# Taking four one-off weight buffers earlier in each expert phase, and moving the embedding copies ahead of the first output copies

## The chip, the cores and the metric

The program runs on one core of a Trainium2 chip. The metric is the device time of one execution in microseconds (us); lower is better. The core has a tensor engine (PE), a vector engine (DVE), a scalar engine (ACT), a general engine (POOL), a queue processor (SP) that here only issues transfers, and 16 DMA engines that move data between HBM and the on-chip memory (SBUF).

## The reference

Four decoder layers run over 256 positions of width 1024, in float32. Layer i first mixes tokens (0 and 3: a gated convolution, 1: retention, 2: a spatial gating MLP), then applies a mixture of experts, then adds a gated embedding:

```
x   = layer_norm(ALPHA * x + mixer(x))
ffn = sum over the 16 experts e of combine[:, e] * ((silu(x @ w_gate[e]) * (x @ w_up[e])) @ w_down[e])
x   = layer_norm(ALPHA * x + ffn)
x   = x + sigmoid(x @ ple_w_gate + b) * (p @ ple_w_proj)
```

The router gives each position two experts. All the experts' weights are read in every layer: 16 experts x 3 matrices x 1024 x 512 floats, 96 pieces ("slots") of 128 x 2048 floats, 1024 KB each.

## The kernel before, in words

Every engine's instructions stand in program order, and the order is written out by hand. SP issues all weight transfers of a layer in one list, first in, first out; before each it waits until the buffer that it fills is free, so a transfer that must wait holds up all behind it.

**Expert phase.** Two experts are worked on together, as a pair; there are 8 pairs (numbered 0 to 7). PE consumes the 96 expert slots of a layer in the fixed order `STREAM` (line 91): pair 0's four gate and four up slots are k = 0 to 7; pair 1's gate slots are 8 to 11, its first up slots 12 and 13; pair 0's down slots are 14, 15, 17, 18; pair 1's last up slots are 16 and 19; and so on to k = 95. Each slot is 8 matmuls on line 1092 (`pair_product`), and the last of them adds 1 to the semaphore `experts_used`. Between slots PE gathers the rows of later pairs (line 1084), transposes (lines 710, 1164), and puts outputs back (line 1102). At the end of a layer's expert phase x is added (line 1142).

**Buffers.** `expert_places` (line 112) decides which of 22 SBUF places holds slot k. The first 22 slots of the issue order fill each place once (`order`). Four places are used once only, as their memory is needed for something else soon: `("spare", 0)` and `y` (their memory takes pair 0's outputs), `xg` (it takes the gathered rows of pairs 2 and 3) and `("emb", 0)` (it takes the embedding product). `once` gives each of these its k by the constants of line 96; the other 18 places, the ring, get the k that are left, in order. From k = 22 on, a slot goes to the ring place whose last slot is the oldest, and `wait_place` (line 527 on) has SP wait until `experts_used` shows that this older slot is consumed. With the constants of before, k = 22, 23, 24, ... wait for slots 0, 1, 2, 3, 4, 6, 7, 8, 9, 10, 11, 12, 13, 16, 17, 18, 20, 21, and then for k - 18.

The issue order of the places is not a matter of k: the list of places stands in `order`, and which of their transfers go out during the mixer is in `BEHIND` (line 106). The last of the first 22 are `raw` 2, `x` and `emb`, issued when the expert phase begins.

**The embedding product.** PE computes p @ ple_w_proj into PSUM banks 0 to 3 before the expert phase. In `experts` of the scalar engine (line 1503 on), pair 1's turn ends with a wait for slot `LAST_K`, the one that lies in `emb`, and four copies of the banks into `emb` (`save_embedding`). PE waits for these copies (`emb_ready`) in pair 3, where the banks are written anew. `save_y(p - 1, c, bank)` copies the down products of the pair before out of banks 6 and 7, and DVE then takes the rest (`save_y` there); PE waits for pair 0's in pair 2.

Of the kernel before, what the change touches and what calls it, by code (L numbers as in the profile page):

```python
# [92 lines left out]
ROW = {"gate": 0, "up": 4, "down": 8}  # L93


SPARE_K, EARLY_K, LATE_K, LAST_K = 14, 5, 15, 19
WHOLE = 2
QUICK = 4
MERGED = 6
# [12 lines left out]
def expert_places():  # L112

    starts, out = slot_starts(), []
    for layer in range(DEPTH):
        n = starts[layer][1]
        raw, high = [("raw", i) for i in range(RING)], [("high", i) for i in range(HIGH)]
        tail = [("high", HIGH_OF[n - 3 + i]) for i in range(3)]
        work, xg, y = [("work", i) for i in range(4)], ("xg", 1), ("y", 0)
        free = [("spare", 0), ("spare", 1), ("norm", 0), ("bias", 0)]  # L120
        dense = [raw[4], raw[5], high[0]]
        first = [[*free, *work[:3], *dense, xg, work[3], y],
                 [*free, *dense, *work[:2], xg, *work[2:], y],
                 [*free, *dense, work[0], xg, *work[1:], y]][layer % 3]
        order = [*first, raw[3], tail[0], raw[0], tail[1], raw[1], tail[2], raw[2], ("x", 0), ("emb", 0)]
        n_first = len(order)
        once = {("spare", 0): SPARE_K, xg: EARLY_K, y: LATE_K, ("emb", 0): LAST_K}
        turns = iter([k for k in range(n_first) if k not in once.values()])
        loads = [once[place] if place in once else next(turns) for place in order]
        at = dict(zip(loads, order))  # L130
        ring = [place for place in order if place not in once]
        last = {at[k]: k for k in loads if at[k] in ring}
        given_up = {high[1]: AT[4, "down", 1]}
        at_end = [*raw, high[0], *work, ("x", 0)]
        for k in range(n_first, EXPERT_SLOTS):
            free = [v for v in ring if k < given_up.get(v, EXPERT_SLOTS)]
            if k >= EXPERT_SLOTS - len(at_end):
                free = [v for v in at_end if last[v] < EXPERT_SLOTS - len(at_end)]
                free = [v for v in free if k - last[v] > 10] or [min(free, key=last.get)]
                at[k] = free[0]  # L140
            else:
                at[k] = min(free, key=last.get)
            last[at[k]] = k
        out.append(([at[i] for i in range(EXPERT_SLOTS)], loads + list(range(n_first, EXPERT_SLOTS))))
    return out
# [62 lines left out]
def build(nc, A, out):  # L208
# [9 lines left out]
    with ctx:  # L218
# [32 lines left out]
        xg = arena("xg", XT, 2, KD, SEQ)  # L251
        x_whole = xg[:, 0, :, :]
        emb = arena("emb", EMB, T, D)
# [254 lines left out]
        def quads(bank, n=4):  # L508

            return psum[:, bank, :].rearrange("p (j n) -> p j n", j=n)  # L510
# [795 lines left out]
        def _(act):  # L1306
# [186 lines left out]
            def save_embedding(L, t):  # L1493
                wait_rows(act, L, t, emb_in_psum, L + 1, starts[L][2])
                for c in range(2):
                    copy(emb[:, t, c * NB:(c + 1) * NB], psum[:, 2 * t + c, :]).then_inc(emb_ready, 1)
# [6 lines left out]
            def experts(L):  # L1503
                n_gate = starts[L][2]

                m = scratch[L % 3]

                def save_gather(Q, i, bank):
                    act.wait_ge(xg_in_psum, 16 * L + 4 * Q + i + 1)
                    copy(xg[:, Q % 2, 2 * i:2 * i + 2, :], quads(bank, 2)).then_inc(xg_ready, 1)  # L1510

                def save_hT(p):
                    act.wait_ge(ht_in_psum, PAIRS * L + p + 1)
                    copy(m.hT[:, :, :], quad(5)).then_inc(ht_ready, 1)

                def save_y(p, c, bank):
                    act.wait_ge(experts_used, expert_done(L, p, "down", 2 * c + 1))
                    for rows, t in output_parts(p):
                        copy(outputs(L, p, t)[0][rows, c * NB:(c + 1) * NB], psum[rows, bank, :]).then_inc(y_hi, 1)

                for i in range(4):
                    save_gather(0, i, (5, 6, 7, 5)[i])
                def sigmoid(p):
                    act.wait_ge(experts_used, expert_done(L, p, "gate", 3))
                    copy(m.hid, psum[:, 4, :], ACT.Sigmoid).then_inc(sig_ready, 1)

                for p in range(PAIRS - 1):
                    if p:
                        save_hT(p - 1)
                    sigmoid(p)  # L1530
                    if p // 2 + 1 < NG:
                        for half in range(2):
                            save_gather(p // 2 + 1, p % 2 * 2 + half, 7 - half)
                    if p:
                        save_y(p - 1, 0, 6)
                        save_y(p - 1, 1, 7)
                    if p == 1:
                        act.wait_ge(experts_used, EXPERT_SLOTS * L + LAST_K + 1)
                        for t in range(T):
                            save_embedding(L, t)  # L1540
                save_hT(PAIRS - 2)
                sigmoid(PAIRS - 1)
                save_y(PAIRS - 2, 0, 6)
                save_y(PAIRS - 2, 1, 7)
                save_hT(PAIRS - 1)
                stop[0] = starts[L + 1][2] if L + 1 < DEPTH else n_gate + 4
                save_y(PAIRS - 1, 0, 4)
                save_y(PAIRS - 1, 1, 6)

                act.wait_ge(flag_ready, L + 1)  # L1550
                crowded = act.value_load(flag[0:1, 0:1], min_val=0, max_val=NE)
                with act.If(crowded > 0):
                    o = over[L]
                    for r in range(ROUNDS):
                        i = PAIRS * r
                        with act.Fori(0, PAIRS) as p:
                            for q in range(2):
                                wait_over(act, L, "tensor", f"xg{q}", r, p)
                                copy(xg_over[:, 4 * q:4 * q + 4, :], quad(4 + q)).then_inc(o["scalar"], 1)
                            wait_over(act, L, "tensor", "gate", r, p)  # L1560
                            copy(m.hid, psum[:, 6, :], ACT.Sigmoid).then_inc(o["scalar"], 1)
                            wait_over(act, L, "tensor", "turn", r, p)
                            copy(m.hT[:, :, :], quad(4)).then_inc(o["scalar"], 1)
                            wait_over(act, L, "tensor", "down", r, p)
                            for c in range(2):
                                copy(y_over[0][:, c * NB:(c + 1) * NB], psum[:, 6 + c, :]).then_inc(o["scalar"], 1)
# [615 lines left out]
```

## Time and profile before

| what | value |
|---|---|
| median of 3 runs | 1598.45 us (1597.99 to 1598.78) |
| the profiled execution: its own time | 1598.78 us |
| its span | 1596.9 us |
| PE busy | 1575.7 us, 99% of the span |
| DVE busy, ACT busy | 743.1 us (47%), 515.0 us (32%) |
| moved by DMA | 534.41 MB, 335 GB/s over the span |
| 1024 KB expert slots moved | 384 of 504 weight transfers |

The span is what the profile covers; some 1.9 us of the execution's time lie outside it. A busy PE is not a PE at its peak. "Issue to landing" of a transfer is the time from SP's instruction to the moment its data may be used, its time in the queue behind earlier transfers with it.

### The profile page before, as it was taken

The numbers are of one execution on the slowest core, as the hardware profiler recorded it, in microseconds if no ns is written. First come the engines' busy times: TensorE is split into PE (matmuls) and PEld (weight loads), VectorE is DVE, ScalarE is ACT, GpSimd is POOL, SyncE is SP. The second block draws the span as 40 slices with busy tenths as digits, with TensorE's granted clock in tenths as the row PEclk, the third lists the DMA queues.
The fourth block names the chain that finished last, engine by engine and source line by source line (L and its number), as shares of the span: only waits on it lengthen the run. The fifth ranks groups of instructions, "written<-read, shape, count | busy, mean of one in ns | idle before, by whom it ended". The sixth has DMA issues, their size and how long they took to land.

```text
span 1596.9 us, 17946 instructions
## 1 busy us (share of the span) xinstructions
PE 1575.7 (99%) x7472; PEld 938.0 (59%) x7472; DVE 743.1 (47%) x1155; ACT 515.0 (32%) x653; POOL 45.6 (3%) x47
## 2 busy tenths in 40 slices
PE   9999999999999999999999999999999999999998
PEld 7874433378877744333788887643434887434335
DVE  5671222294757622222956755512224667222227
ACT  5521222154433212211544443222212553132113
POOL 0000000000000000001020000000010000000010
PEclk9999999999999999999999999999999999999999
DMA  9879999976536799999755556799999677999992
GB/s 362 339 310 422 421 421 420 421 278 257 182 135 239 309 383 420 422 421 420 311 227 203 183 211 263 313 421 421 421 420 419 239 275 312 375 422 420 422 420 105
DMA packets 75147, 534.41 MB, mean 335 GB/s; under 512 B 8976, under 2 KB 9264, under 8 KB 10544
## 3 DMA queue, kind: packets, MB, share of 16 engines
q1 hardware_dynamic: 73728, 530.93, 82.4%
q0 software_dynamic: 1328, 2.21, 0.4%
q8 instruction: 64, 1.05, 0.3%
q14 instruction: 27, 0.22, 0.0%
HBM read 532.06 MB, written 1.05 MB: 334 GB/s over the span
## 4 chain that ended last, share of the span: by engine, by line
PE 88%; DMA 7%; DVE 4%; ACT 1%; issue 1%; SPq 0%; DVEq 0%; ACTq 0%
PE psum L1092 38%; PE psum L699 11%; PE psum L701 11%; PE psum L700 11%; PE psum L1084 4%; PE psum L710 3%; DMA expert_high<-in_experts 3%; DMA expert_work<-in_experts 3%; PE psum L1044 2%; PE psum L850 2%; DVE w_lo L1621 2%; PE psum L1102 1%; PE psum L1037 1%; DMA raw<-in_slots 1%; PE psum L989 1%; PE psum L934 1%
## 5 line engine op out<-in xcount | busy, mean ns | idle before, releaser
L1621 DVE TENSOR_TENSOR w_lo<-raw,w_hi 128x2048 fp32r<-128x2048 f32 (+1 forms) x128 | 268.2, 2111 | 190.7 <-ACT w_hi L1310 190.3
L1310 ACT ACTIVATE w_hi<-raw 128x2048 fp32r<-128x2048 f32 (+1 forms) x128 | 221.8, 1751 | 156.8 <-PE psum L701 104.8
L699 PE MATMUL psum<-w_hi,xT_hi 128*128 128x512 f32 x672 | 264.9, 394 | 1.0 <-DVE w_lo L1621 1.0
L701 PE MATMUL psum<-w_hi,xT_lo 128*128 128x512 f32 x672 | 261.8, 390 | 0.0
L700 PE MATMUL psum<-w_lo,xT_hi 128*128 128x512 f32 x672 | 261.5, 389 | 0.0
L1310 ACT ACTIVATE work<-psum 128x512 f32<-128x512 f32 x152 | 85.8, 597 | 311.2 <-PE psum L710 208.7
L1092 PE MATMUL psum<-raw,xg 128*64 128x512 f32 x736 | 170.4, 594 | 0.9 <-ACT work L1310 0.5
L1621 DVE TENSOR_TENSOR work_r<-psum,work_r 128x512 fp32r<-128x512 f32 (+1 forms) x100 | 67.6, 688 | 183.0 <-ACT spare_r L1310 98.8
L699 PEld LDWEIGHTS psum<-w_hi,xT_hi 128*128 128x128 f32 x672 | 126.2, 188 | 27.5 <-issue 1.0
L701 PEld LDWEIGHTS psum<-w_hi,xT_lo 128*128 128x128 f32 x672 | 126.1, 188 | 26.7
L700 PEld LDWEIGHTS psum<-w_lo,xT_hi 128*128 128x128 f32 x672 | 126.3, 188 | 25.8 <-issue 0.2
L1092 PEld LDWEIGHTS psum<-raw,xg 128*64 128x64 f32 x736 | 51.9, 137 | 102.6 <-issue 99.5
L1310 ACT ACTIVATE work_r<-psum 128x512 fp32r<-128x512 f32 (+1 forms) x100 | 57.7, 594 | 163.3 <-PE psum L1092 158.6
L1092 PE MATMUL psum<-expert_work,xg 128*64 128x512 f32 x480 | 109.7, 593 | 0.2
L1310 ACT ACTIVATE xg<-psum 128x512 f32<-128x512 f32 x84 | 49.7, 597 | 180.3 <-PE psum L710 98.1
L2027 DVE TENSOR_REDUCE cg<-psum 128x1 f32<-128x256 f32 x32 | 13.6, 424 | 189.9 <-PE psum L1164 189.9
L699 PE MATMUL psum<-w_hi,work_r 128*128 128x512 f32 x224 | 89.1, 398 | 2.7 <-DVE w_lo L1621 1.9
L701 PE MATMUL psum<-w_hi,work_r 128*128 128x512 f32 x224 | 87.3, 390 | 0.0
L700 PE MATMUL psum<-w_lo,work_r 128*128 128x512 f32 x224 | 87.2, 389 | 0.0
L1092 PE MATMUL psum<-expert_high,xg 128*64 128x512 f32 x352 | 83.6, 595 | 1.4 <-ACT work L1310 1.4
L1092 PEld LDWEIGHTS psum<-expert_work,xg 128*64 128x64 f32 x480 | 33.9, 137 | 67.4 <-issue 65.1
L1621 DVE TENSOR_TENSOR spare_r<-psum,spare_r 32x512 fp32r<-32x512 f32 (+1 forms) x48 | 32.8, 683 | 83.0 <-ACT spare_r L1310 82.8
(175 smaller groups left out, 1714.0 us busy)
## 6 DMA issues: line engine op xcount, KB each, us to landing
raw<-in_experts SPq DMA_DIRECT2D x128, 1024.0 KB, 14.0
raw<-in_slots SPq DMA_DIRECT2D x120, 1024.0 KB, 5.0
expert_work<-in_experts SPq DMA_DIRECT2D x96, 1024.0 KB, 13.2
expert_high<-in_experts SPq DMA_DIRECT2D x68, 1024.0 KB, 12.9
expert_spare<-in_experts SPq DMA_DIRECT2D x24, 1024.0 KB, 13.0
expert_norm<-in_experts SPq DMA_DIRECT2D x20, 1024.0 KB, 10.0
expert_bias<-in_experts SPq DMA_DIRECT2D x20, 1024.0 KB, 9.2
x<-in_experts SPq DMA_DIRECT2D x20, 1024.0 KB, 14.7
```

The lines of the kernel that those rows point to most:

```text
L699: mm(out, lhs[0], rhs[0], start=start, stop=False)
L700: mm(out, lhs[0], rhs[1], start=False, stop=False)
L701: return mm(out, lhs[1], rhs[0], start=False, stop=stop)
L710: last = nc.tensor.transpose(psum[:, bank, i * P:(i + 1) * P], c, ident[:, :])
L850: last = mm(bank, x_whole[:, 2 * at + j, 0:P], w[:, 2 * j + c, :], start=start, stop=stop)
L934: last = mm(psum[:, 4 + k % 4, :], sT[:, h, (c + s) * P:(c + s + 1) * P], rv[:, s, h * DV:(h + 1) * DV], start=s == 0, stop=s == c)
L989: mm(tiles(psum[:, 4 + k % 4, 0:SVB]), sgu_wT[:, b // 2, :], sv[:, c, 3 * b:3 * b + 3, :], start=True, stop=True).then_inc(vs_in_psum, 1)
L1044: last = mm(psum[:, 2 * t + c, :], pT[:, j, t * P:(t + 1) * P], whole[:, 2 * j + c, :], start=j == 0, stop=j == 1)
L1084: last = mm(quad_rows(psum[:, bank, j * SEQ:(j + 1) * SEQ], t), m.x_split[a][:, t, chunk], m.pick[:, t, Q * P:(Q + 1) * P], start=a == 0, ...
L1092: last = mm(psum[columns(e), bank, :], lhs(j, e), w[:, 2 * j + e, :], start=start and j == 0, stop=stop and j == 1)
L1310: return nc.scalar.activation(dst, src, func)
L1621: return tt(lo, whole, hi.bitcast(F), ALU.subtract)
```

## The change

Four constants change. The slots in the four one-off places become k = 0 (`spare`, was 14), k = 3 (`xg`, was 5), k = 9 (`y`, was 15) and k = 10 (`emb`, was 19). SP issues its transfers in the same order of places, of the same size, but with other slots in them. In the scalar engine's pair 1 the four embedding copies and their wait (now for slot 10) stand ahead of pair 0's four output copies.

```diff
-SPARE_K, EARLY_K, LATE_K, LAST_K = 14, 5, 15, 19
+EARLY_K, LATE_K, LAST_K = 3, 9, 10
...
-        once = {("spare", 0): SPARE_K, xg: EARLY_K, y: LATE_K, ("emb", 0): LAST_K}
+        once = {("spare", 0): 0, xg: EARLY_K, y: LATE_K, ("emb", 0): LAST_K}
...
                             save_gather(p // 2 + 1, p % 2 * 2 + half, 7 - half)
-                    if p:
-                        save_y(p - 1, 0, 6)
-                        save_y(p - 1, 1, 7)
                     if p == 1:
                         act.wait_ge(experts_used, EXPERT_SLOTS * L + LAST_K + 1)
                         for t in range(T):
                             save_embedding(L, t)
+                    if p:
+                        save_y(p - 1, 0, 6)
+                        save_y(p - 1, 1, 7)
```

By `expert_places`, the waits of the ring's first reloads move with it: k = 22, 23, 24, ... now wait for slots 1, 2, 4, 5, 6, 7, 8, 11, 12, 13, 14, 15, 16, 17, 18, 19, 20, 21. From k = 38 on they are as before.

On PE, the start of layer 0's expert phase (k = 0 to 5; the name ahead of the comma is the place the weights lie in), the difference:

```order
 L1092 MATMUL psum<-expert_spare,xg 64x512 x4
 L1084 MATMUL psum<-work_r 128x2x2x32 x8
+L1092 MATMUL psum<-expert_spare,xg 64x512 x4
+L1084 MATMUL psum<-work_r 128x2x2x32 x8
 L1092 MATMUL psum<-expert_norm,xg 64x512 x4
-L1084 MATMUL psum<-work_r 128x2x2x32 x8
+L1092 MATMUL psum<-expert_xg,xg 64x512 x4
+L1177 TENSOR_LOAD flag
+L1177 ISA x2
 L1092 MATMUL psum<-expert_bias,xg 64x512 x4
 L1092 MATMUL psum<-expert_work,xg 64x512 x4
```

The rows with + are those of the changed kernel. `spare` is read twice in a row (places 0 and 1 of it), `norm` is one slot later and `xg` comes at k = 3, so the ring places `norm`, `bias` and `work` are each given back one or two slots later.

On PE, k = 12 to 18 of layer 0, before:

```order
L1092 MATMUL psum<-expert_high,xg 64x512 x4
L1092 MATMUL psum<-raw,xg 64x512 x4
L1092 MATMUL psum<-expert_spare,work 64x512 x4
L1092 MATMUL psum<-expert_work,work 64x512 x4
L1092 MATMUL psum<-expert_high,xg 64x512 x4
L1092 MATMUL psum<-raw,work 64x512 x4
L1092 MATMUL psum<-expert_high,work 64x512 x4
```

and in the changed kernel:

```order
L1092 MATMUL psum<-expert_high,xg 64x512 x4
L1092 MATMUL psum<-expert_work,xg 64x512 x4
L1092 MATMUL psum<-raw,work 64x512 x4
L1092 MATMUL psum<-expert_high,work 64x512 x4
L1092 MATMUL psum<-raw,xg 64x512 x4
L1092 MATMUL psum<-expert_high,work 64x512 x4
L1092 MATMUL psum<-raw,work 64x512 x4
```

`spare` and `y` (here the second `expert_work`) are gone from this stretch, and ring places stand in their stead.

On the scalar engine, pair 1 of layer 0:

```order
 L1310 ACTIVATE xg<-psum 128x512 x2
-L1310 ACTIVATE work_r<-psum 128x512
-L1310 ACTIVATE spare_r<-psum 128x512
-L1310 ACTIVATE work_r<-psum 128x512
-L1310 ACTIVATE spare_r<-psum 128x512
 L1310 ACTIVATE emb<-psum 128x512 x4
+L1310 ACTIVATE work_r<-psum 128x512
+L1310 ACTIVATE spare_r<-psum 128x512
+L1310 ACTIVATE work_r<-psum 128x512
+L1310 ACTIVATE spare_r<-psum 128x512
```

The four output copies now stand behind the four embedding copies; nothing else moves there.

## Rows read from the trace of the kernel before

**Rows 1.** The page: PE's busy time, and GB/s in 40 slices.

```profile
PE 1575.7 (99%) x7472; PEld 938.0 (59%) x7472; DVE 743.1 (47%) x1155; ACT 515.0 (32%) x653; POOL 45.6 (3%) x47
...
GB/s 362 339 310 422 421 421 420 421 278 257 182 135 239 309 383 420 422 421 420 311 227 203 183 211 263 313 421 421 421 420 419 239 275 312 375 422 420 422 420 105
```

**Rows 2.** The chain that ended last, in order of time: start us, us, what.

```profile
280.62 20.59 DMA expert_work<-in_experts
...
1525.33 20.59 DMA expert_work<-in_experts
```

**Rows 3.** Timeline of PE, end of layer 0's expert phase: start, us, line, operation.

```profile
298.77 1.94 PE L1092 MATMUL psum<-expert_work,work 128*64 128x512 f32 x8 [0.55 <-DMA expert_work<-in_experts]
301.25 1.94 PE L1092 MATMUL psum<-expert_work,work 128*64 128x512 f32 x8 [0.55 <-DMA expert_work<-in_experts]
```

**Rows 4.** Windows: us; busy PE, PEld, DVE, ACT, POOL; PEclk, DMA share, GB/s.

```profile
148.00:152.00 4.00, 4.00 (x20) 1.29 (x18) 0.00 (x0) 0.00 (x0) 0.00 (x0) 1.00 1.00 414
...
264.00:268.00 4.00, 3.53 (x21) 1.29 (x20) 1.62 (x5) 1.09 (x2) 0.00 (x0) 1.00 1.01 422
...
296.00:300.00 4.00, 3.35 (x16) 0.97 (x16) 1.44 (x2) 0.60 (x1) 0.00 (x0) 1.00 1.02 424
```

**Rows 5.** Timeline of SP, layer 0: its issues of reloads k = 22, 23, 30, 32, 33, 34.

```profile
119.59 0.33 SPq L572 DMA_DIRECT2D expert_spare<-in_experts  x1
122.50 0.33 SPq L572 DMA_DIRECT2D expert_norm<-in_experts  x1
...
139.91 0.33 SPq L572 DMA_DIRECT2D expert_high<-in_experts  x1
...
143.34 0.33 SPq L572 DMA_DIRECT2D raw<-in_experts  x1
147.97 0.33 SPq L572 DMA_DIRECT2D expert_high<-in_experts  x1
149.69 0.33 SPq L572 DMA_DIRECT2D raw<-in_experts  x1
```

**Rows 6.** Timeline of PE, layer 0: the gathers before k = 12, and k = 12.

```profile
143.86 2.20 PE L1084 MATMUL psum<-work_r 128*128 128x128 f32 x16
145.99 1.94 PE L1092 MATMUL psum<-expert_high,xg 128*64 128x512 f32 x8
```

**Rows 7.** DMA issues of eight windows (last: us to landing), from 338, 72, 119, 122, 139, 147, 149, 277.

```profile
raw<-in_slots SPq DMA_DIRECT2D x1, 1024.0 KB, 4.8
...
raw<-in_slots SPq DMA_DIRECT2D x1, 1024.0 KB, 5.7
...
expert_spare<-in_experts SPq DMA_DIRECT2D x1, 1024.0 KB, 8.6
...
expert_norm<-in_experts SPq DMA_DIRECT2D x1, 1024.0 KB, 9.6
...
expert_high<-in_experts SPq DMA_DIRECT2D x1, 1024.0 KB, 9.6
...
expert_high<-in_experts SPq DMA_DIRECT2D x1, 1024.0 KB, 9.0
...
raw<-in_experts SPq DMA_DIRECT2D x1, 1024.0 KB, 9.8
...
expert_work<-in_experts SPq DMA_DIRECT2D x1, 1024.0 KB, 19.1
```

**Rows 8.** DMA queues in 128 to 129 us and in 149 to 150 us: packets, MB, share.

```profile
q8 instruction: 1, 0.02, 6.3%
...
q8 instruction: 1, 0.02, 6.4%
```

**Rows 9.** Timeline of ACT, layer 0, pair 1.

```profile
146.10 0.60 ACT L1310 ACTIVATE xg<-psum 128x512 f32<-128x512 f32 x1 [0.52 <-PE psum L1084]
153.12 0.60 ACT L1310 ACTIVATE work_r<-psum 128x512 fp32r<-128x512 f32 x1 [6.43 <-PE psum L1092]
...
159.99 2.06 ACT L1310 ACTIVATE emb<-psum 128x512 f32<-128x512 f32 x4 [0.63 <-PE psum L1092]
```

## The prediction, made before the changed kernel ran

> **What bounds the kernel now.** I read the page first: the tensor engine (PE) is busy 99% of the span, which would say that nothing else matters [rows 1]. But busy is not the end of it. The GB/s line has four long runs at 420 to 422, one for each layer's expert phase: there the DMA engines are full [rows 1]. One slot of 1024 KB (1.0486 MB) at 421 GB/s takes 2.49 us, while PE needs 1.72 us for a slot's eight matmuls (the step from one release to the next, 147.97 to 149.69 [rows 5]) and, with gathers and transposes between (2.2 us in one piece [rows 6]), some 2 us on average. So in the expert phase the queue is slower than its consumer, and PE lives on the 22 slots loaded ahead. Next the chain of waits: it holds four pieces of a DMA of 20.59 to 20.8 us, one near each layer's end; the first and last stand in [rows 2]. There the stock is used up, and PE starts slots 90 and 91 of layer 0 one per 2.48 us, each released by its landing [rows 3]. The windows say the same: PE idles 0.65 us of 4 at 296 to 300 us, while it has no idle at 148 to 152 and only 0.47 us at 264 to 268 [rows 4]. In all a layer loses about 2 us to these waits, but the point is another: from the first reload (issued at 119.59 [rows 5]) to those last slots the queue is never empty (share 1.00 to 1.02 [rows 4]), so the last landings, and PE with them, come later by whatever time the queue stands still in between.
>
> **The change, part by part.**
>
> *The ring's reloads ask later.* SP's order, sizes and counts of transfers stay. What moves is the slot whose consumption each reload waits for: one to three slots later for k = 22 to 37. Does the queue run dry? A load that finds it empty lands 4.8 us after its issue (the first of [rows 7]); one that finds work lands 2.49 us behind the load ahead. So a landing is the later of (landing ahead + 2.49) and (issue + 4.8). Through layer 0:
> - k = 22 is now issued where k = 23 was, at 122.50, and would land alone at 127.3; before, it landed at 119.59 + 8.6 = 128.19 [rows 5, 7]. No gap.
> - k = 23 to 28 now wait for slots 2, 4, 5, 6, 7, 8; their backlog shrinks but lasts, k = 26 being within 0.1 us of a gap. I take nothing.
> - k = 29 waited for slot 8, now for slot 11, whose release is the one at 143.34 (before, k = 32 used it) [rows 5]. It lands at 148.14. Before, it landed one load (2.49) ahead of k = 30, that is of 139.91 + 9.6 = 149.51 [rows 5, 7], so at 147.02. The queue has stood still 1.1 us.
> - k = 30 waited for slot 9, now for slot 12. Slot 12 lies behind the transposes and gathers of pair 1 [rows 6], so its release comes 4.63 us after slot 11's, at 147.97 [rows 5]. It lands at 152.77, against 149.51 before: 3.26 us late in all.
> - k = 31 is issued at 149.69 [rows 5] and could land alone at 154.5, but the load ahead allows 155.26. No gap, nor any later: each further release comes 1.72 us after the one before, faster than the queue takes them, and k = 38 on waits as before.
>
> So the queue stands still 3.26 us in each layer, for the same k and the same gathers in all four: **4 x 3.26 = 13.0 us**. For the bounds: the 4.8 may be 4.8 to 5.7, as a load landed 5.7 us after issue with the queue still at work (the second of [rows 7]). At 5.7, k = 30 lands at 153.67, 4.16 late: 16.6 us. Below nothing is excluded, since a later issue can't empty a queue earlier. That the load is asked for 8 us later doesn't hurt in itself: its slot is needed 18 slots, over 30 us, behind the one it waits for.
>
> *One DMA engine's delay comes back.* Before, k = 22 landed at 128.19 and k = 23, issued at 122.50, at 132.10: 3.9 us apart instead of 2.49, though the queue was full [rows 5, 7]. At 128 to 129 us one packet of another queue, an instruction fetch, passed [rows 8]. I read it so: the packet sits on one of the 16 engines and puts that one 1.4 us behind; a landing counts when the slowest is through, so the delay is paid once. Another such packet at 149 to 150 us cost nothing: k = 33 and 34 landed at 147.97 + 9.0 = 156.97 and 149.69 + 9.8 = 159.49, 2.5 us apart [rows 5, 7, 8]; it fell on an engine that was ahead. With the new gap at k = 29 and 30 all engines start level again, and the late one's delay is swallowed by the standstill already counted. The next packet then costs its 1.4 us anew: **4 x 1.4 = 5.6 us**. Its bounds are 0 (no packet counts again) and 5.6 (one per layer; further ones fall on engines that are ahead).
> On the counting, the Trainium skill's page "DMA: Bandwidth & Descriptors", section "Why a DMA increments its semaphore by 16 and not by 1", has it that engines finish independently and only the full 16 means that all has landed. By that rule this second term stands and the sum is 18.6; were the load one unit shared by all engines, a packet of 0.02 MB would be too small to see and the sum 13.0. That k = 23 came 1.4 us late for it agrees with the page.
>
> *The four one-off places are read earlier.* `emb` is the tightest, read at k = 10. It is issued just ahead of k = 22 and lands one load before it, near 125.7; k = 10 starts two slots and a set of gathers before k = 12's 145.99 [rows 6], near 139.7: 14 us in hand. The others are issued in the mixer. Cost nothing; without that cover each would be a wait of its own length.
>
> *The scalar engine's copies.* Its last gather copy ends at 146.70 and it then idles until 153.12, for pair 0's down product [rows 9]. The four embedding copies take 2.06 us [rows 9] and fit, to about 148.8; slot 10 is long consumed. The output copies behind them, and the vector engine and PE (pair 2) behind those, wait no longer. The copies leave 159.99 [rows 9], where nobody waited for them, PE being without idle time there. Bounds: no gain (PE has no wait that this could end), and a loss of 4 x 2.06 = 8.2 us if the cover were gone. I take zero, the idle time being three times the copies.
>
> **Sum.** 1598.78 us (the profiled execution's own time) + 13.0 + 5.6 = 1617.4; from the median of the runs, 0.33 us lower, **1617.0 us**. At a layer's end PE is held by the landings already, with 0.5 us or less between them [rows 3], so no slack absorbs a late queue; the waits spread forward to about k = 84. What follows in the layer, the gate's slots in the same queue among it, shifts whole.
>
> **Rivals.**
> - *No repeated packet delay*: only the standstill counts, 1598.45 + 13.0 = 1611.5. For it: the engines' stagger is inferred from three landings. Against it: the 3.9 us gap has no other candidate in the profile.
> - *A restart costs more than 4.8 us*: with 5.7 and the packets, 1598.45 + 16.6 + 5.6 = 1620.7. For it: no row shows a load issued within a microsecond of an emptying queue. Against it: loads to an idle queue agree at 4.8.
> - *The clock falls.* The longer stretch of waits lets TensorE's granted clock drop from 2.4 to 1.2 GHz; a slot then takes 3.44 us instead of 2.49 for the last seven held slots and instead of 1.72 for the four behind: 7 x 0.95 + 4 x 1.72 = 13.5 us, in one layer at least: 1630. Against it: at 296 to 300, with PE idle in each slot, the clock is 1.00 [rows 4]. The Trainium skill's page "TensorE: Matmul & The Clock Gate", section "Part 1: The HAM clock gate", says that an idle engine is throttled; by its rule the time would be that 1630, and the trace so far doesn't bear it out.
> - *Not slower*: the stock covers the standstill. It holds if the landings at the layer's end have over 4.7 us in hand, or if what holds PE there is not the queue but the chain from PE over ACT and DVE. The lost time then costs nothing, and an earlier embedding could at best take off one 0.47 us wait a layer [rows 4]: 1596.6 to 1598.5. Against it: PE's idle time there is released by the DMA itself [rows 3], behind 19.1 us of queue (the last of [rows 7]).
>
> **How the numbers follow.** Forecast 0.57, no repeat 0.20, dearer restart 0.13, clock 0.03, not slower 0.07 (faster 0.03, same 0.04). The measurement tells about 0.2%, 3.2 us, from no change. All but the last lie over that: slower 0.93, same 0.04, faster 0.03. The range takes in the no-repeat case and the dearer restart with a microsecond around: 1610 to 1621.
>
> **What would show it.** In the new profile SP's issues after 143 us of layer 0 should be k = 29 at 143.3 and k = 30 at 148.0; the DMA share of 144 to 152 us should fall to about 0.7; a later landing, not k = 23's alone, should be 3.9 us behind its neighbour. PE should be without idle time until about slot 84 of each layer and then idle some 4.7 us more than before, all released by DMA, and the layers' ends should lie 4.7, 9.3, 14.0 and 18.6 us later. A DMA share that stays at 1.01, or new idle time in pairs 1 to 3, would make the prediction wrong.

## The result, and the profile after

The changed kernel takes 1623.61 us (median of 4 runs, 1621.17 to 1628.25) against 1598.62 us of the kernel before beside it (4 runs, 1597.99 to 1599.99): a ratio of 1.0158, 95% interval 1.0134 to 1.0183, or 25.0 us more. The forecast was 1617.0 us with a range of 1610 to 1621, so the sign was right and the size was not. The profiled execution of the changed kernel was its shortest run, 1620.4 us with a span of 1618.5 us; the traces therefore explain 21.6 us of span, and single executions of the changed kernel scatter by some microseconds about that.

Where the time shows up is PE. The page of the changed kernel, engines and GB/s in 40 slices, to set beside [rows 1]:

```profile
PE 1582.4 (98%) x7472; PEld 936.1 (58%) x7472; DVE 744.3 (46%) x1155; ACT 514.6 (32%) x653; POOL 45.6 (3%) x47
...
GB/s 364 333 321 366 422 421 421 421 273 258 183 139 243 292 349 423 421 421 421 309 229 203 180 202 259 327 391 422 420 421 410 244 266 302 341 423 420 422 420 104
```

The fourth slice, which covers 121 to 162 us, has 366 GB/s instead of 422. Every layer has such a slice where its expert phase begins (349, 391 and 341 later on, in place of 383, 421 and 375). Those are the reloads that the change moves. The waits of PE, the changed kernel (in total, times, longest):

```profile
PE psum L1092 <- DMA expert_work<-in_experts: 10.7, 20, 1.4
PE psum L1092 <- DMA raw<-in_experts: 7.1, 14, 0.6
PE psum L1092 <- DMA expert_high<-in_experts: 2.9, 5, 0.7
```

and the same view of the kernel before:

```profile
PE psum L1092 <- DMA expert_work<-in_experts: 2.2, 4, 0.6
...
PE psum L1092 <- DMA raw<-in_experts: 1.4, 3, 0.6
PE psum L1092 <- DMA expert_high<-in_experts: 1.1, 2, 0.6
```

Waits for landings grew from 4.7 to 20.7 us and from 9 to 39 times. That is 16.0 of the 21.6 us; PE's busy time took 6.7 more (1.1 too much together, which other gaps gave back). Both are one thing: a slot that has to wait starts alone and shows 1.94 us, where slots back to back step by 1.72, and 30 more such slots times 0.22 make 6.6 us. The timeline of PE near the end of layer 0, changed kernel, to set beside [rows 3]:

```profile
279.71 1.94 PE L1092 MATMUL psum<-expert_work,xg 128*64 128x512 f32 x8 [0.72 <-DMA expert_work<-in_experts]
...
304.44 1.94 PE L1092 MATMUL psum<-expert_work,work 128*64 128x512 f32 x8 [0.56 <-DMA expert_work<-in_experts]
306.94 1.94 PE L1092 MATMUL psum<-expert_work,work 128*64 128x512 f32 x8 [0.56 <-DMA expert_work<-in_experts]
```

The same 2.5 us per slot as before, each released by its landing, but it begins earlier: the first such wait is at k = 79, 277 us (the line at 279.71 is k = 80), and at k = 81, 80 and 79 in the other layers. Up to there PE is on the old schedule. The last slot, k = 95, starts 5.7, 10.8, 15.6 and 21.7 us later than before in the four layers (316.85 in place of 311.19 us in layer 0, 1577.58 in place of 1555.92 in layer 3).

Now the head of the queue. Windows of the changed kernel (busy PE, PEld, DVE, ACT, POOL; PEclk, DMA share, GB/s):

```profile
122.00:126.00 4.00, 4.00 (x24) 2.03 (x24) 0.00 (x0) 0.60 (x1) 0.00 (x0) 1.00 1.00 401
126.00:130.00 4.00, 4.00 (x20) 1.15 (x16) 0.69 (x1) 0.60 (x1) 0.00 (x0) 1.00 0.88 338
130.00:134.00 4.00, 4.00 (x28) 2.74 (x28) 1.02 (x4) 1.19 (x2) 0.00 (x0) 1.00 0.93 320
134.00:138.00 4.00, 4.00 (x21) 1.29 (x18) 0.75 (x1) 0.00 (x0) 0.00 (x0) 1.00 1.00 399
138.00:142.00 4.00, 4.00 (x22) 1.30 (x20) 0.00 (x0) 0.00 (x0) 0.00 (x0) 1.00 0.97 399
142.00:146.00 4.00, 4.00 (x30) 2.88 (x28) 1.62 (x5) 1.84 (x4) 0.00 (x0) 1.00 0.99 385
146.00:150.00 4.00, 4.00 (x20) 1.29 (x18) 0.00 (x0) 2.37 (x5) 0.00 (x0) 1.00 0.61 223
150.00:154.00 4.00, 4.00 (x22) 1.38 (x20) 0.04 (x1) 1.08 (x2) 0.00 (x0) 1.00 0.99 369
```

The kernel before, the first six of the same windows:

```profile
122.00:126.00 4.00, 4.00 (x24) 1.88 (x22) 0.00 (x0) 0.60 (x1) 0.00 (x0) 1.00 1.01 426
126.00:130.00 4.00, 4.00 (x22) 1.29 (x18) 0.69 (x1) 0.60 (x1) 0.00 (x0) 1.00 1.02 426
130.00:134.00 4.00, 4.00 (x28) 2.60 (x26) 1.02 (x4) 1.19 (x2) 0.00 (x0) 1.00 1.01 420
134.00:138.00 4.00, 4.00 (x22) 1.31 (x20) 0.75 (x1) 0.00 (x0) 0.00 (x0) 1.00 1.02 424
138.00:142.00 4.00, 4.00 (x22) 1.42 (x20) 0.00 (x0) 0.00 (x0) 0.00 (x0) 1.00 1.00 418
142.00:146.00 4.00, 4.00 (x32) 2.70 (x26) 1.62 (x5) 1.66 (x3) 0.00 (x0) 1.00 1.01 422
```

The standstill that the forecast had counted is there, at 146 to 150 (share 0.61). But the queue is behind long before it. From 122 to 146 us it moves 1.18 MB less than before (4 us times the sum of the GB/s of six windows: 8.97 against 10.14 MB), which is 2.8 us of its work at 421 GB/s. And the share does not tell: 1.00 goes with 399 or 401 GB/s, 0.93 with 320.

The landings, one by one, say when. SP's issues in layer 0, changed kernel (k = 22, 23, 24, then 25 to 27 and 28 to 29 grouped, then 30 and 31):

```profile
122.23 0.33 SPq L572 DMA_DIRECT2D expert_spare<-in_experts  x1
125.13 0.33 SPq L572 DMA_DIRECT2D expert_norm<-in_experts  x1
128.57 0.33 SPq L572 DMA_DIRECT2D expert_bias<-in_experts  x1
130.28 6.23 SPq L572 DMA_DIRECT2D expert_work<-in_experts  x3
137.91 5.48 SPq L572 DMA_DIRECT2D raw<-in_experts  x2
147.69 0.33 SPq L572 DMA_DIRECT2D expert_high<-in_experts  x1
149.40 0.33 SPq L572 DMA_DIRECT2D expert_work<-in_experts  x1
```

The times from issue to landing of five of them, from the windows of 122, 125, 128, 142 and 147 us (last number):

```profile
expert_spare<-in_experts SPq DMA_DIRECT2D x1, 1024.0 KB, 7.1
...
expert_norm<-in_experts SPq DMA_DIRECT2D x1, 1024.0 KB, 6.7
...
expert_bias<-in_experts SPq DMA_DIRECT2D x1, 1024.0 KB, 7.3
...
raw<-in_experts SPq DMA_DIRECT2D x1, 1024.0 KB, 7.5
...
expert_high<-in_experts SPq DMA_DIRECT2D x1, 1024.0 KB, 7.6
```

Put together with the other windows of that view. "Left" is the work still queued at the issue (landing ahead less issue), "rule" the forecast's rule (landing ahead + 2.49, or issue + 4.8). All of the changed kernel's times in this stretch are 0.3 us earlier than before's. Times to landing are given to 0.1 us, so the last columns are good to 0.1 or 0.2 us.

| k | issue | to landing | landing | left | rule | late by |
|---|---|---|---|---|---|---|
| 22 | 122.23 | 7.1 | 129.3 | 3.2 | 127.9 | 1.4 |
| 23 | 125.13 | 6.7 | 131.8 | 4.2 | 131.8 | 0 |
| 24 | 128.57 | 7.3 | 135.9 | 3.2 | 134.3 | 1.6 |
| 25 | 130.28 | 8.0 | 138.3 | 5.6 | 138.4 | 0 |
| 26 | 134.5 | 7.2 | 141.7 | 3.8 | 140.8 | 0.9 |
| 27 | 136.18 | 7.9 | 144.1 | 5.5 | 144.2 | 0 |
| 28 | 137.91 | 8.7 | 146.6 | 6.2 | 146.6 | 0 |
| 29 | 143.06 | 7.5 | 150.6 | 3.5 | 149.1 | 1.5 |
| 30 | 147.69 | 7.6 | 155.3 | 2.9 | 153.1 | 2.2 |
| 31 | 149.40 | 8.4 | 157.8 | 5.9 | 157.8 | 0 |

(k = 22's landing ahead is the last of the first 22, near 125.4 us, one load before k = 22 of before.) The five loads asked for with 2.9 to 3.8 us of work left land 7.1 to 7.6 us after their issue and come 0.9 to 2.2 us later than the rule; the five with 4.2 us or more follow it. k = 22's 1.4 us is not all new: before, k = 23 was 1.4 us late [rows 5, 7], and now it is on time. At k = 30 the queue is 6.1 us behind the kernel before (155.3 + 0.3 against 149.51), and layer 0's k = 95 uses its slot 5.7 us later. I call a queue with some 2 to 4 us of work left a thin queue below.

At k = 30 layer 0 is the worst of the four, and a thin load is not always late. In layer 3, k = 22 was asked for with 3.3 us left and is on time, 5.8 us after its issue; in layer 1, k = 30 had 2.4 us left and landed after 4.9:

```profile
expert_spare<-in_experts SPq DMA_DIRECT2D x1, 1024.0 KB, 5.8
...
expert_work<-in_experts SPq DMA_DIRECT2D x1, 1024.0 KB, 4.9
```

What is steady is the sum: set against the kernel before, with each layer's last load ahead of the reloads (k = 21) as the zero, k = 28 lands 2.3, 2.2, 2.6 and 2.3 us later in the four layers. The traces of this kernel, the kernel before and all the experiments, all layers, k = 22 to 49, give the same picture in the mean of how far a landing lies behind the rule:

| left at the issue, us | loads | mean, us | over 0.3 us late | largest, us |
|---|---|---|---|---|
| under 2 | 22 | 0.2 | 3 | 2.6 |
| 2 to 3.5 | 120 | 1.2 | 101 | 2.8 |
| 3.5 to 4 | 68 | 0.7 | 52 | 1.9 |
| 4 to 4.5 | 36 | 0.4 | 17 | 1.5 |
| 4.5 to 5.5 | 146 | 0.1 | 10 | 1.5 |

### The profile page after: what moved, and what is told of

It reads as the page before. It is cut to its first block, busy times and chain, and to the rows that moved or that the text cites. A ratio compares the mean times of both kernels' runs of the same rounds, so it can differ in the third digit from the quotient of the medians.

```text
span 1618.5 us, 17946 instructions
## 1 busy us (share of the span) xinstructions
PE 1582.4 (98%) x7472; PEld 936.1 (58%) x7472; DVE 744.3 (46%) x1155; ACT 514.6 (32%) x653; POOL 45.6 (3%) x47
## 4 chain that ended last, share of the span: by engine, by line
PE 82%; DMA 12%; DVE 4%; ACT 1%; issue 1%; SPq 0%; POOL 0%; DVEq 0%; ACTq 0%; POOLq 0%
PE psum L1092 32%; PE psum L699 11%; PE psum L701 11%; PE psum L700 11%; DMA expert_work<-in_experts 7%; DMA expert_high<-in_experts 5%; PE psum L1084 4%; PE psum L710 3%; PE psum L1044 2%; PE psum L850 2%; DVE w_lo L1621 1%; PE psum L1102 1%; PE psum L1037 1%; PE psum L989 1%; PE psum L934 1%
## 5 line engine op out<-in xcount | busy, mean ns | idle before, releaser
L1092 PE MATMUL psum<-raw,xg 128*64 128x512 f32 x704 | 165.0, 595 | 4.0 <-DMA raw<-in_experts 3.5
L1092 PE MATMUL psum<-expert_work,xg 128*64 128x512 f32 x512 | 119.3, 596 | 6.7 <-DMA expert_work<-in_experts 6.7
L1092 PE MATMUL psum<-expert_high,xg 128*64 128x512 f32 x320 | 76.0, 595 | 3.2 <-DMA expert_high<-in_experts 1.8
L1092 PE MATMUL psum<-raw,work 128*64 128x512 f32 x320 | 75.5, 594 | 3.6 <-DMA raw<-in_experts 3.6
```

The source lines that it names most:

```text
L1092: last = mm(psum[columns(e), bank, :], lhs(j, e), w[:, 2 * j + e, :], start=start and j == 0, stop=stop and j == 1)
```

## The experiments

All are the kernel before with one edit. They ran in four series, each with the kernel before beside them; its medians were 1599.67, 1599.26, 1600.93 and 1598.93 us. A ratio and its interval are an estimate of their own, while the microseconds behind them are the difference of the two medians, so the two can differ by about 1 us. The constants' waits can be had without the constants, by a table that overrides what a reload waits for (`LATER`, in `wait_place`):

```diff
+LATER = {30: 11}
...
                     before_it = max(j for j in range(k) if places[L][j] == places[L][k])
+                    before_it = LATER.get(k, before_it)
```

Below, only the table is given. It was chosen because it leaves PE's and ACT's order, the places and the transfers as they are.

### First series: the parts of the change

**e1_places_only**: the four constants as in the change, the scalar engine's order as before.

```diff
-SPARE_K, EARLY_K, LATE_K, LAST_K = 14, 5, 15, 19
+EARLY_K, LATE_K, LAST_K = 3, 9, 10
...
-        once = {("spare", 0): SPARE_K, xg: EARLY_K, y: LATE_K, ("emb", 0): LAST_K}
+        once = {("spare", 0): 0, xg: EARLY_K, y: LATE_K, ("emb", 0): LAST_K}
```

> The four one-off places get the slots of the changed kernel (k = 0, 3, 9, 10), but the scalar engine keeps the order of before: pair 0's four output copies, then the embedding copies. Theory of the queue (the late reloads do all of it, the order on the scalar engine nothing): as the changed kernel, about 1621 to 1625 us, with the same shifts of +5 to +6 us a layer. Rival (the moved copies are part of the excess over the 18.6 us forecast): 2 to 6 us less than the changed kernel, 1617 to 1619 us.

Measured 1626.5 us (4 runs, 1623.85 to 1626.7), ratio 1.0161 (1.0145 to 1.0178), +26.8 us. Against the changed kernel's +25.0, moving the embedding copies ahead saves and costs nothing that can be seen.

**e2_waits_only**: the waits of the changed kernel alone.

```diff
+LATER = {22: 1, 23: 2, 24: 4, 25: 5, 26: 6, 27: 7, 28: 8, 29: 11, 30: 12, 31: 13, 32: 14, 33: 15, 34: 16, 35: 17, 36: 18, 37: 19}
```

> The kernel before with every slot in its old place and only the waits of the reloads k = 22 to 37 set to the slots that the changed kernel waits for (1, 2, 4, 5, 6, 7, 8, 11 to 19). Theory of the queue: what costs is the moment at which SP may ask, not which place holds what, so this is as slow as the changed kernel: 1620 to 1626 us. Rival (something in the new places or the new order of the data costs): well under that, down to the 1598.6 us of before.

Measured 1620.22 us (4 runs, 1618.75 to 1622.49), ratio 1.0124 (1.0107 to 1.0141), +20.6 us. The waits carry nearly all. The 6 us between this and e1 was taken up again in e11 and e12.

**e3_k30_short** and **e4_k30_deep**: one wait each, k = 30 one slot short of the gathers, and behind them.

```diff
+LATER = {30: 11}
```

> The kernel before with one wait changed: reload k = 30 waits for slot 11 instead of 9, so in layer 0 it is issued at 143.3 us instead of 139.9, some 3.2 us before the load ahead of it lands. By the rule of my prediction (a landing is the later of landing ahead + 2.49 and issue + 4.8) it would land at 148.1, ahead of its turn: cost 0, 1598.6 us. Rival rule (a load asked for less than about 4 us before the queue runs out lands only 6.5 to 7 us after its issue, since engines run dry one by one and restart with long packets): 0.5 to 1.6 us a layer, 1601 to 1605 us.

```diff
+LATER = {30: 12}
```

> The kernel before with one wait changed: reload k = 30 waits for slot 12 instead of 9, so the queue is surely empty once in each layer, and k = 31 to 33 are issued right behind it. By the rule of my prediction: standstill 3.26 us and one packet delay of 1.4 us a layer, +18.6 us, 1617 us. If the packet delay does not come back: +13.0, 1611.6 us. If an empty queue restarts with long packets: over 18.6, up to 25 us, 1620 to 1624 us.

Short: 1605.15 us (6 runs, 1603.56 to 1607.27), ratio 1.0037 (1.0024 to 1.0049), +5.5 us, where the rule had 0 and the rival up to 1605. Deep: 1617.76 us (4 runs, 1616.22 to 1618.48), ratio 1.0113 (1.0097 to 1.013), +18.1 us, where the rule with the packet's delay had 18.6. So an empty queue behaves as forecast.

The +5.5 us of e3 is not shown to be the thin queue's. Its k = 30, asked for with 3.5 to 4.0 us left, comes 0.6 us behind the rule in layer 0 and on time in the three others; here layers 0 and 2:

```profile
expert_high<-in_experts SPq DMA_DIRECT2D x1, 1024.0 KB, 7.1
...
expert_work<-in_experts SPq DMA_DIRECT2D x1, 1024.0 KB, 6.2
```

In layers 1 to 3 the queue is at most 0.3 us behind the kernel before as far as k = 50. The rest of the 5.5 us came later in the layers and between them, and no run tells why. The windows of e4_k30_deep and the issue at 147.75 us to its landing:

```profile
142.00:146.00 4.00, 3.99 (x30) 2.89 (x28) 1.62 (x5) 1.78 (x4) 0.00 (x0) 1.00 0.68 283
146.00:150.00 4.00, 4.00 (x20) 1.29 (x18) 0.00 (x0) 0.48 (x1) 0.00 (x0) 1.00 0.34 68
150.00:154.00 4.00, 4.00 (x22) 1.31 (x20) 0.00 (x0) 1.08 (x2) 0.00 (x0) 1.00 1.00 420
...
expert_high<-in_experts SPq DMA_DIRECT2D x1, 1024.0 KB, 4.9
```

One window at 283 GB/s and one at 68, then at once 420; and 4.9 us to landing, against 7.6 for the same k in the changed kernel, whose queue still had 2.9 us to do.

### Second series: which waits

**e5_waits_22_28** and **e6_waits_29_37**: the table of e2 in two halves.

```diff
+LATER = {22: 1, 23: 2, 24: 4, 25: 5, 26: 6, 27: 7, 28: 8}
```

> The kernel before with the waits of reloads k = 22 to 28 alone set to the later slots 1, 2, 4, 5, 6, 7, 8; from k = 29 on all as before. My prediction took nothing for these seven: 1598.6 to 1600 us. Rival (the thin backlog): with each of them asked for only some 2 to 4 us before the queue runs out, engines run dry one by one and restart with long packets; in the changed kernel the landings were 2.4 to 3.5 us late by k = 28, so +9 to +14 us here, 1608 to 1614 us, though no landing rule of mine shows a standstill.

```diff
+LATER = {29: 11, 30: 12, 31: 13, 32: 14, 33: 15, 34: 16, 35: 17, 36: 18, 37: 19}
```

> The kernel before with the waits of reloads k = 29 to 37 alone set to the later slots 11 to 19; k = 22 to 28 as before. This holds the whole standstill that my prediction counted. By its rule +18.6 us, 1617 to 1618 us. If the excess of the changed kernel over the forecast sat here (long packets at k = 29 and 30): as the changed kernel, 1622 to 1626 us.

The first half: 1613.92 us (4 runs, 1613.22 to 1617.32), ratio 1.0098 (1.0081 to 1.0115), +14.7 us. This is the step that the forecast had priced at nothing. The windows of e5_waits_22_28:

```profile
126.00:130.00 4.00, 4.00 (x20) 1.15 (x16) 0.69 (x1) 0.60 (x1) 0.00 (x0) 1.00 1.01 344
130.00:134.00 4.00, 4.00 (x28) 2.73 (x28) 1.02 (x4) 1.19 (x2) 0.00 (x0) 1.00 0.75 299
134.00:138.00 4.00, 4.00 (x22) 1.30 (x19) 0.75 (x1) 0.00 (x0) 0.00 (x0) 1.00 1.03 383
```

At 126 to 130 the share is 1.01 and 344 GB/s are moved: the DMA engines look full, yet their packets take longer.

The second half: 1619.7 us (4 runs, 1618.93 to 1622.17), ratio 1.0131 (1.0114 to 1.0148), +20.4 us against the rule's 18.6. Both of its waiting loads, k = 29 (1.1 to 1.3 us of work left) and k = 30 (0.1 to 0.3), land 4.7 to 5.0 us after issue in every layer, so a nearly empty queue restarts as cleanly as an empty one; they come 1.1 to 1.3 and 3.2 to 3.4 us later than before, as forecast. Its k = 31 is thin again (3.0 to 3.1 us left) and 0.4 to 1.4 us late. The two halves together make 35.1 us, all of the table 20.6, no more than this half alone: a queue that is late already has less to lose at the gathers, since a standstill is measured from the last landing.

**e7_spare_xg** and **e8_y_emb**: the constants in two halves, with the order of the scalar engine as before.

```diff
-SPARE_K, EARLY_K, LATE_K, LAST_K = 14, 5, 15, 19
+SPARE_K, EARLY_K, LATE_K, LAST_K = 0, 3, 15, 19
```

> Half of the change: spare at k = 0 and xg at k = 3, but y and emb at 15 and 19 and the scalar engine's order as before. The reloads k = 22 to 33 then wait for slots 1, 2, 4, 5 and so on to 13, k = 34 on as before. By my prediction's rule no standstill: 1598.6 to 1600 us. By the thin backlog the same as the kernel in which k = 22 to 28 alone are late: 1608 to 1614 us.

```diff
-SPARE_K, EARLY_K, LATE_K, LAST_K = 14, 5, 15, 19
+SPARE_K, EARLY_K, LATE_K, LAST_K = 14, 5, 9, 10
```

> The other half: y at k = 9 and emb at k = 10, spare and xg at 14 and 5 as before, and the scalar engine's order of before. Reloads k = 22 to 29 wait as before, k = 30, 31, 32 for slots 11, 12, 13 and k = 33 to 37 for 15 to 19. By my prediction's rule k = 31 lands 0.8 us late, and a packet delay of up to 1.4 us comes back: +3 to +9 us, 1602 to 1608 us. By the thin backlog something more: 1606 to 1611 us. The two halves by either theory add up to less than the whole, since the whole empties the queue and a half only thins it.

`spare` and `xg` early: 1613.37 us (4 runs, 1612.78 to 1616.66), ratio 1.0086 (1.007 to 1.0103), +14.1 us, the price of e5, whose waits for k = 22 to 28 it has. (Its waits for k = 29 to 34 are one slot later, too, which e5's are not; the expectation left out k = 34.) `y` and `emb` early: 1615.45 us (4 runs, 1612.28 to 1617.13), ratio 1.0099 (1.0081 to 1.0117), +16.2 us, above every number that the rule or the thin queue gave for it. Either pair of one-off places costs nearly as much as all four.

### Third series: the places themselves, and one wait of the first group

**e10_y_emb_waits**: the waits of e8 alone.

```diff
+LATER = {30: 11, 31: 12, 32: 13, 33: 15, 34: 16, 35: 17, 36: 18, 37: 19}
```

> Every slot in its old place, and only the waits of reloads k = 30 to 37 set to those that the kernel with y at 9 and emb at 10 has (11, 12, 13, 15 to 19). Theory (only the moment of asking counts): as that kernel, 1612 to 1617 us. Rival (the places add something of their own, as the 5 us between the kernel with the new places and the one with the new waits may say): 1608 to 1611 us.

Measured 1615.48 us (4 runs, 1612.26 to 1616.09), ratio 1.0099 (1.0083 to 1.0114), +14.6 us: as e8, so its price is in the waits.

**e9_k22_short**: k = 22 alone.

```diff
+LATER = {22: 1}
```

> The kernel before with one wait changed: reload k = 22 waits for slot 1 instead of 0, so in layer 0 it is issued at 122.5 us instead of 119.6, 2.9 us before the load ahead lands, with all 16 engines still level. By my prediction's rule nothing: 1599 us. By the thin backlog (engines that run dry restart with long packets, and here none is behind the others to cover it): k = 22 lands up to 1.8 us late, but an instruction packet puts one engine 1.4 us behind soon after and covers most of it: 0 to 2 us a layer, 1599 to 1607 us. If it is as cheap as the single late reload k = 30 (+1.4 us a layer at most), the cost of the changed kernel is one of many thin reloads in a row rather than of the first.

Measured 1602.73 us (11 runs, 1601.02 to 1607.4), ratio 1.0016 (1.0006 to 1.0026), +1.8 us. This one thin moment (3.2 us left) is cheap: the rate dips (381 GB/s below) and is back at 422 from 130 on.

```profile
122.00:126.00 4.00, 4.00 (x24) 2.03 (x24) 0.00 (x0) 0.60 (x1) 0.00 (x0) 1.00 0.96 381
...
130.00:134.00 4.00, 4.00 (x28) 2.69 (x28) 1.02 (x4) 1.20 (x2) 0.00 (x0) 1.00 1.00 422
```

In layers 0 and 1 k = 22 comes 1.4 and 1.5 us late, and in return k = 23's own 1.4 us of before [rows 7] are no longer to be paid: k = 23 is issued right behind it and lands 9.4 us later. In layers 2 and 3 k = 22 is on time.

**e11_waits_again** and **e12_places_again**: e2 and e1 once more, side by side. Their edits are those shown above.

> The kernel with only the waits of k = 22 to 37 moved, beside the next one on the same chip with more rounds. If only the waits count, both have the same median within 1.5 us, near 1622 us. If the places add something, this one stays some 4 to 6 us below, near 1620 us.

> The kernel with the new places and the scalar engine's old order, beside the one before on the same chip. Only the waits count: near 1622 us, as that one. The places add something: near 1626 us.

Waits: 1621.35 us (1619.2 to 1622.69), ratio 1.0133 (1.0117 to 1.0148), +20.4. Places: 1620.23 us (1618.66 to 1621.25), ratio 1.0129 (1.0114 to 1.0145), +19.3. No difference. The gap of the first series did not come back, though the kernel of e1 and e12 is the same one, and its two medians lie 26.8 and 19.3 us over the kernel before; so a single difference here is good to some 4 us, whatever its interval. That bears on the result's 25.0, too: three of four measurements of this set of waits gave 19 to 21 us, e1's 26.8.

### Fourth series: how the first group's price is spread

**e13_waits_22_25**, **e14_waits_26_28** and **e15_waits_24_28**. The rival was that k = 26 alone, within 0.1 us of a gap in the forecast, makes it.

```diff
+LATER = {22: 1, 23: 2, 24: 4, 25: 5}
```

> The kernel before with the waits of k = 22 to 25 alone set to the later slots 1, 2, 4, 5. If only a gap by the landing rule costs (that is k = 26's): within 1 us of the kernel before, since these four land alone earlier than their turn. If every thin reload slows engines: +4 to +10 us, as the landings of the changed kernel were 0.9 to 1.7 us late at k = 24.

```diff
+LATER = {26: 6, 27: 7, 28: 8}
```

> The kernel before with the waits of k = 26 to 28 alone set to the later slots 6, 7, 8. If the gap at k = 26 makes the whole cost: +10 to +14 us. If the row of thin reloads makes it: +2 to +7 us, and this one and the kernel with k = 22 to 25 add up to about the 14.7 us of all seven.

```diff
+LATER = {24: 4, 25: 5, 26: 6, 27: 7, 28: 8}
```

> The kernel before with the waits of k = 24 to 28 alone set to the later slots 4, 5, 6, 7, 8; k = 22 and 23 as before. If the cost lies with the row: +8 to +13 us, between the kernel with three and the one with seven late waits. If it lies with k = 26 alone: as the kernel with k = 26 to 28 late.

Waits 22 to 25: 1608.84 us (5 runs, 1606.85 to 1610.38), ratio 1.0059 (1.0046 to 1.0072), +9.9 us. Waits 26 to 28: 1607.79 us (6 runs, 1607.43 to 1613.28), ratio 1.0058 (1.0046 to 1.0071), +8.9 us. Waits 24 to 28: 1612.37 us (5 runs, 1609.4 to 1613.55), ratio 1.0076 (1.0063 to 1.0089), +13.4 us. A gap at k = 26 can't be the whole cause, since e13 leaves k = 26 as it was and still pays 9.9 us. The windows of e13_waits_22_25, k = 22 to 24 in flight:

```profile
126.00:130.00 4.00, 4.00 (x20) 1.15 (x16) 0.69 (x1) 0.60 (x1) 0.00 (x0) 1.00 1.02 344
130.00:134.00 4.00, 4.00 (x28) 2.74 (x28) 1.02 (x4) 1.20 (x2) 0.00 (x0) 1.00 0.92 309
```

The expectation that e13 and e14 add up to e5's 14.7 us did not hold: they make 18.8. The price grows with the number of late waits, less than in proportion: 1.8 us for one, 9 to 10 for a group, 14.7 for all seven. The number is not all of it, though. Of e14's three late waits only k = 26 meets a thin queue, with 2.2 to 2.4 us left, and it alone lands 1.8 to 2.8 us behind the rule in every layer, in layer 0 at 7.7 us:

```profile
expert_work<-in_experts SPq DMA_DIRECT2D x1, 1024.0 KB, 7.7
```

By k = 28 e14's queue is 2.0 to 2.9 us behind the kernel before, and e5's, with seven late waits, only 2.3 to 2.5. So how thin the queue is counts as much as how often. What e5 pays beyond that comes at k = 30 or 31, 0.6 to 1.4 us once a layer with over 9 us queued, the size of a packet's delay.

No combination came out below the kernel before; every wait that was put later, by table or by constants, cost time.

## Why the prediction was wrong, point by point

- *The bound.* Right. PE lives on its stock and pays at each layer's end for time the queue lost at its start. In place of the chain's four pieces of 20.6 to 20.8 us [rows 2] there are seven of 25.0 to 27.9; in layers 0 and 3 `expert_work` at 281.67 us has 25.22, the one at 1542.36 us 25.25.

```profile
281.67 25.22 DMA expert_work<-in_experts
...
1542.36 25.25 DMA expert_work<-in_experts
```

- *"k = 23 to 28 ... I take nothing."* **This step failed**, and with it the use of "the later of (landing ahead + 2.49) and (issue + 4.8)". The 4.8 of [rows 7] was taken from a load to an idle queue, and both branches of the rule were then used for a queue that holds 3 to 4 us of work. There a load of layer 0 lands 7.1 to 7.6 us after issue, and one with 2 to 3.5 us left 1.2 us behind the rule in the mean of all traces. The row that hinted at it was in hand: 5.7 us to landing with the queue still at work, the second of [rows 7]. It was used only as a bound for the restart, where 4.9 was measured, and not for loads that never see a gap. This step, priced at 0, costs 14.7 us by itself (e5); inside the whole change it is 2.2 to 2.6 us of queue a layer at k = 28 (146.6 + 0.3 against 144.5 in layer 0). It does not add to the rest: with the waits of k = 29 to 37 late, the first seven make no difference that can be seen (+20.4 without them, +20.6 and +20.4 with them).
- *k = 22, "No gap".* True, but in layer 0 it lands at 129.3 (+ 0.3), 1.4 us behind its old 128.19; k = 23 no longer pays its own 1.4.
- *The standstill at k = 29 and 30.* The issues came at 143.06 and 147.69, forecast 143.3 and 148.0. The landings were 150.6 and 155.3, forecast 148.14 and 152.77: the queue was late by then, and so still had 3.5 and 2.9 us left at both issues; they were thin loads, not clean restarts. In the other layers k = 30 had 2.2 to 2.4 us left and landed after 4.9 to 5.3. The DMA share of 144 to 152 us, forecast about 0.7, was 0.78. Taken alone the step is right: with only k = 30 behind the gathers (e4) it is +18.1 against 13.0 + 5.6 = 18.6, and the landing comes 4.9 us after issue, as the 4.8 had it.
- *The packet's delay, 5.6 us.* The trace of the kernel before supports it: of the sixteen increments by which k = 23's landing is counted, fifteen come at 130.1 to 130.7 us and one at 132.1. So do e4's landings: they are 3.3 to 3.4 us late at k = 30 and 1.0 to 1.5 more by k = 50, and each layer ends 4.5 to 4.7 us later. By the Trainium skill's page "DMA: Bandwidth & Descriptors", section "Why a DMA increments its semaphore by 16 and not by 1", a transfer has landed only when all 16 engines are through; the trace agrees with its fifteen and one. In the changed kernel the two effects can't be told apart. The view foretold, one later landing 3.9 us behind its neighbour, came in layer 0 at k = 22 (3.9), at k = 24 (4.0), at k = 29 (4.0) and at k = 30 (4.7), more often than forecast. These are not one engine's delay: of k = 22's increments three, not one, come 1.4 us behind the others, and k = 28's lie spread over 2.2 us.
- *The sum.* The layers were to end 4.7, 9.3, 14.0 and 18.6 us later; k = 95 is 5.7, 10.8, 15.6 and 21.7 us later in the profiled execution, and the median of the runs 25.0. The term mis-sized is the queue's loss per layer, 4.66 forecast and 4.8 to 6.1 in the trace. The other 3.4 us, from 21.6 to 25.0, lie between executions: in two profiled executions of one kernel, e1's and e12's, the queue loses 6.4 to 7.1 and 4.7 to 5.9 us a layer. With e2, e11 and e12 at +19 to +21 us the forecast's 18.6 looks near, but that is luck: the first seven reloads lose time that it had at nothing, and in three of the layers the gathers then cost less than it had, because the queue is late when it gets there (k = 30 is 1.0 to 1.5 us further behind than k = 28, forecast 3.26). How far the median lies over the range, 2.6 us, is within the scatter of such medians; the failed step is not.
- *PE without idle until about slot 84.* Waits begin at k = 79 to 81, as the queue is later than thought. "Some 4.7 us more" a layer was 4.0 in the waits and 1.7 in slots that start alone.
- *One-off places and the embedding copies cost nothing.* Right: places and waits against waits alone, side by side, +19.3 and +20.4 (e12, e11), and no gain from the new order (e1). The timeline of ACT, changed kernel, to set beside [rows 9], shows the copies in the idle time they were laid in:

```profile
146.31 2.06 ACT L1310 ACTIVATE emb<-psum 128x512 f32<-128x512 f32 x4
152.84 0.60 ACT L1310 ACTIVATE work_r<-psum 128x512 fp32r<-128x512 f32 x1 [4.47 <-PE psum L1092]
```

- *The rivals.* The dearer restart had the better time, 1620.7, by a wrong way: 5.7 us at k = 30, where thin loads from k = 22 on did it and an empty queue took 4.9 (e4). The clock did not fall: with PE idle for a quarter of the window and more at the layer's end, in the changed kernel,

```profile
284.00:288.00 4.00, 2.86 (x15) 0.84 (x16) 0.00 (x0) 0.00 (x0) 0.84 (x1) 1.00 1.01 419
...
304.00:308.00 4.00, 3.00 (x14) 0.97 (x16) 0.75 (x1) 0.00 (x0) 0.00 (x0) 1.00 1.01 420
```

  the granted clock is 1.00, the level of 2.4 GHz. The prediction's 1630 takes PE for an idle engine, and that goes too far: its longest wait for a load in this kernel is 1.4 us, most are about 0.5, and it works between them. "Not slower" is out; the stock doesn't cover the queue.
- *The range.* Its upper end lay 0.3 us over the dearest case written down. A step of six loads, one of them "within 0.1 us of a gap", should have been given a price from the 5.7 us row, and the range with it.

**What stays open.** Why a load asked for in a thin queue often comes later than one in an empty queue would. In the trace the 16 engines end their work one by one, and packets of 8 KB that last 0.31 us in a full queue last longer then: 49 of 1200 in 122 to 150 us of the changed kernel are over 0.5 us and the longest is 1.9, against 1 of 1236 in 122 to 146 us before. A restart of the empty queue has such packets too (twelve of 0.9 to 1.3 us that start within 0.2 us, at 148.7 us of e4), but there they come together. It may be that engines which run dry one by one pay for it one by one; that is argued, not shown. Whether these packets wait for descriptors or for memory no run here tells. Also open is why one thin load costs nothing (e3's k = 30 in three layers) and another 2 us in each layer (e14's k = 26), and why the changed kernel's executions differ by up to 7 us, where those of the kernel before differ by 2.

## What to carry to other kernels

In a queue that bounds a phase, look at how much work is still queued when each transfer is asked for, not only at whether it runs dry; here loads asked for with 2 to 4 us left came about one microsecond late in the mean, some not at all and some 2.8 us, and PE paid at the end of the phase for what the queue had lost. Where the queue is the limit, as here, let the buffers that are used only once be consumed late, so that those which are loaded again come free early; and judge the queue by its GB/s, since the DMA share can stay near 1 while it slows down.

## What the runs showed of the hardware

- A 1024 KB load asked for with 2 to 3.5 us of work left landed 1.2 us behind the rule in the mean of 120 loads, at worst 2.8; with 4.5 to 5.5 us left 0.1 us in the mean of 146. One that finds the queue empty or with up to 1.3 us left lands after 4.7 to 5.0 us (e4, e6); five thin ones in layer 0 of the changed kernel took 7.1 to 7.6.
- A load lands with its slowest engine: before, fifteen of k = 23's sixteen increments come by 130.7 us and the last at 132.1, after one packet of the instruction queue had passed at 128.5 [rows 8].
- A DMA share of 1.01 or 1.02 went with 344 GB/s (e5, e13), where the kernel before moves 420 to 426 at the same share.
- The loss isn't additive: 9.9 and 8.9 us for two groups of waits make 14.7 together; 14.7 and 20.4 for the two halves of the change make 20.4 to 20.6.
